# Forward scan blocks of a bidirectional mLSTM block ordered as one stretch, gates a tile early, weights loaded in parts

### What does this kernel compute?

```python
def reference(x, ...):
    u = rms_norm(x, norm_in_g)
    pool_x, pool_z, m_x, m_z = jnp.split(u @ w_in, 4, axis=-1)          # 4 x 1024 columns
    y_pool = pool_mixer(pool_x, pool_w, pool_scale) * silu(pool_z)      # window means 2/4/8/16, then a matmul by group
    y_m = mlstm_branch(m_x, ...) * silu(m_z)
    return rms_norm(x + concat([y_pool, y_m]) @ w_out, norm_out_g)

def mlstm_branch(u, ...):
    c = silu(centred_depthwise_conv(u, conv_w, conv_b))                 # 5 taps
    q, k, v = headwise(c, w_q), headwise(c, w_k), headwise(u, w_v)      # blocks of 4
    log_i, log_f = gates(concat([q, k, v]))                             # for each direction and head
    h = mlstm_chunkwise(q, k, v, log_i[0], log_f[0]) \
        + flip(mlstm_chunkwise(flip(q), flip(k), flip(v), ...))         # state C (256x256), n and m carried over 32 chunks
    return head_norm(h) * mh_norm_w + skip_w * c
```

### What does the change do?

The x statistics go one tile ahead instead of two, and the load of x stands one step earlier. For blocks 0 to 3 the transposes `ct` move from the head of the gate list to the values of their tile. The merge of blocks 4 to 7 is replaced by `scan_blocks()`: four queues (scan, filling work, gates, x) are interleaved by a target time, and a step whose estimated inputs are not there yet may be passed by one of another queue; gates of a block stand a quarter block ahead of its scan. The fill behind block 7 takes eight elements of the z and pool work of the next pair, whose remainder goes to tiles 31 and 30 of the backward scan. Four weight matrices are loaded by rows of 128, each part tied to a step of TensorE (`pace`); rows 4 to 8 of the output weights follow `mz` of pair 15. The semaphore counts of the consumers, changed to match, are left out here.

```diff
@@ -36,14 +36,34 @@
 def x_list(tiles):
     out = []
     for x in tiles:
-        ahead = [("xstat", x + 2)] if x + 2 < 32 and x not in (3, 4) else []
-        if x == 5:
-            out += [(1.0, [("xstat", 5)]), (1.0, [("xstat", 6)])]
         turn = [("xT", x), ("uTd" if x % 2 else "uTa", x)] if x < N_TPE else [("xtr", x)]
-        more = [("xdma", x + 3)] if 5 <= x + 3 < 32 else []
-        out.append((1.0, [("xn", x)] + ahead))
-        out.append((1.0, turn + more + ([("utst", x // 4)] if x % 4 == 3 and x >= 15 else [])))
+        out.append((1.0, ([("xstat", 5)] if x == 5 else []) + [("xn", x)] + ([("xdma", x + 3)] if 5 <= x + 3 < 32 else [])))
+        ahead = [("xstat", x + 1)] if x + 1 < 32 and x != 4 else []
+        out.append((1.0, turn + ahead + ([("utst", x // 4)] if x % 4 == 3 and x >= 15 else [])))
     return out
+
+
+def pace(name, i):
+
+    if name == "px":
+        return ("mx", 1 + i // 4, 1 + 2 * (i % 4))
+    if name == "pz":
+        return ("mx", 3 + i // 4, 1 + 2 * (i % 4))
+    if name == "mz":
+        return ("conv", 7, i)
+    return ("U", 0, 28 + i // 4, i % 4)
+
+
+WO_ROWS = (12, 13, 14, 15, 9, 10, 11, 0, 1, 2, 3)
+
+
+def paced(steps, names):
+
+    behind = {}
+    for name, n in names:
+        for i in range(n):
+            behind.setdefault(pace(name, i), []).append(("wld", name, i))
+    return [s for st in steps for s in [st] + behind.get(st, [])]
 
 
 def a_list(b):
@@ -57,7 +77,7 @@
         out.append((1.1, [("conv", 0, 7)]))
         return out
     for cc in range(8):
-        out.append((1.7, [("mx", b, cc)] + ([("wld", "mz")] if b == 7 and cc == 7 else [])))
+        out.append((1.7, [("mx", b, cc)]))
     for cc in range(8):
         out.append((1.1, [("conv", b, cc)]))
     if b >= 4:
@@ -69,7 +89,7 @@
 
 
 def kv_list(T):
-    return [(0.5, [("vt", T, 0)]), (0.5, [("vt", T, 1), ("va1", T)] + ([("vrst", T)] if T >= 16 else []))]
+    return [(0.5, ([("ct", T)] if T < 16 else []) + [("vt", T, 0)]), (0.5, [("vt", T, 1), ("va1", T)] + ([("vrst", T)] if T >= 16 else []))]
 
 
 def scan_list(d, T, kv=()):
@@ -98,7 +118,7 @@
 
 def b_list(b):
 
-    out = [(2.0, [("ct", T) for T in range(4 * b, 4 * b + 4)] + [("gate", b), ("gb1", b)]), (3.5, [("gexp", b), ("gln", b)])]
+    out = [(2.0, ([("ct", T) for T in range(4 * b, 4 * b + 4)] if b >= 4 else []) + [("gate", b), ("gb1", b)]), (3.5, [("gexp", b), ("gln", b)])]
     if b < 4:
         out += [(2.0, [("suf", b)]), (0.8, [("gc", b), ("gz", b)]), (1.0, [("gx", b)])]
         for T in range(4 * b, 4 * b + 4):
@@ -111,8 +131,6 @@
     out += kv_list(4 * b)
     for T in range(4 * b, 4 * b + 4):
         out += scan_list(0, T, kv_list(T + 1) if T % 4 != 3 else ())
-        if b == 7 and T < 31:
-            out.append((0.0, [("wld", "out", T - 28)]))
     return out
 
 
@@ -124,13 +142,112 @@
 
     first, second = px_elements(2 * p + 1), px_elements(2 * p) if p >= 8 else []
     if p == 15:
-        return first + second + [(1.75, [("mz", p, j)]) for j in range(4)]
+        return first + second + [(1.75, [("mz", p, j)] + ([("wld", "wo2")] if j == 3 else [])) for j in range(4)]
     out = first + [(1.75, [("pz", p + 1, 0)]), (1.75, [("pz", p + 1, 1)])]
     out += [(0.35, [("band", p + 1, 0)]), (1.75, [("pz", p + 1, 2)]), (0.35, [("band", p + 1, 1)]), (1.75, [("pz", p + 1, 3)])]
     if p == 7:
         return out + [(0.35, [("band", 8, 2)]), (0.35, [("band", 8, 3)])]
-    out += [(0.0, ([("wld", "out", 3)] if p == 14 else []) + [("ldu", p - 1)]), (0.35, [("band", p + 1, 2)]), second[0], (0.35, [("band", p + 1, 3)]), second[1]]
+    out += [(0.0, [("ldu", p - 1)]), (0.35, [("band", p + 1, 2)]), second[0], (0.35, [("band", p + 1, 3)]), second[1]]
     return out + [(1.75, [("mz", p, j)]) for j in range(4)]
+
+
+
+LENGTH = {"mx": 1.73, "conv": 1.08, "q": 0.25, "gate": 1.6, "gc": 0.7, "vt": 0.22, "S": 0.45, "B": 0.67, "U": 0.25,
+          "px": 1.73, "pz": 1.75, "mz": 1.75, "band": 0.35}
+
+
+def needs(st):
+
+    if st[0] == "mx":
+        b = st[1]
+        return [("xtr", min(4 * b + 4, 31))] + ([("vt", 4 * b - 5, 1), ("gate", b - 2)] if b >= 6 else [])
+    if st[0] == "conv" and st[1] >= 6:
+        return [("S", 0, 4 * st[1] - 5)]
+    if st[0] == "q" and st[1] >= 6:
+        return [("B", 0, 4 * st[1] - 5, 1)]
+    if st[0] == "gate":
+        return [("conv", st[1], 7)]
+    if st[0] == "ct":
+        return [("conv", st[1] // 4, 7)] + ([("U", 0, st[1] - 4, 3)] if st[1] >= 20 else [])
+    if st[0] == "px":
+        return [("conv", 7, 7)]
+    if st[0] == "mz":
+        return [("S", 0, 27)]
+    if st[0] == "band":
+        return [("B", 0, 27, 1)]
+    if st[0] == "S":
+        return [("q", st[2] // 4, 7)]
+    return []
+
+
+def scan_blocks():
+
+
+    def spread(start, length, elements):
+        total, at, out = sum(w for w, _ in elements), 0.0, []
+        for w, steps in elements:
+            out.append((start + length * at / total, steps))
+            at += w
+        return out
+
+    scan, gates, fill, tiles = [], [], [], []
+    for i in range(4):
+        b = 4 + i
+        gates += spread(i - 0.25, 0.2, [(1.0, [("ct", 4 * b + n) for n in range(3)] + [("gate", b), ("gb1", b)]), (1.0, [("gexp", b), ("gln", b)]),
+                                        (1.0, [("gc", b), ("gz", b)]), (1.0, [("gx", b)])])
+        elements = [(0.0, [("ct", 4 * b + 3)])] + kv_list(4 * b)
+        for T in range(4 * b, 4 * b + 4):
+            elements += scan_list(0, T, kv_list(T + 1) if T % 4 != 3 else ())
+        scan += spread(i, 1.0, elements)
+        if i < 3:
+            fill += spread(i - 0.2, 1.0, a_list(b + 1))
+        if i < 2:
+            tiles += spread(i - 0.2, 1.0, x_list([x for x in range(4 * b + 9, 4 * b + 13) if x < 32]))
+    fill += spread(2.8, 1.1, [(0.0, [("ldu", 14)])] + bulk_list(15)[:4] + bulk_list(14)[:8] + bulk_list(15)[4:])
+    out, placed, now, pd, bb, state = [], set(("xtr", x) for x in range(25)) | set(("vt", x, 1) for x in range(16)), 0.0, 0.0, 0.0, {}
+    placed |= set(("conv", 4, cc) for cc in range(8)) | set(("q", 4, cc) for cc in range(8))
+
+    def ready(st):
+        if st[0] == "U":
+            return max(pd, state.get(("vt", st[2]), 0.0))
+        if st[0] == "B":
+            return max(bb, state.get((0, st[2] - 1, 2 * st[3] + 1), 0.0), state.get(("vt", st[2]), 0.0), state.get(("S", st[2]), 0.0))
+        if st[0] == "gc":
+            return state.get(("gate", st[1]), 0.0)
+        if st[0] == "vt":
+            return state.get(("gc", st[1] // 4), 0.0)
+        return 0.0
+
+    def first(steps):
+        return next((st for st in steps if st[0] in LENGTH), None)
+
+    def allowed(steps):
+        return all(n in placed for st in steps for n in needs(st))
+
+    while scan or gates or fill or tiles:
+        heads = sorted((q[0][0], n) for n, q in enumerate((scan, fill, gates, tiles)) if q and allowed(q[0][1]))
+        n = heads[0][1]
+        queue = (scan, fill, gates, tiles)[n]
+        if n in (0, 2) and first(queue[0][1]) and ready(first(queue[0][1])) > now:
+            n = next((m for at, m in heads if m == 1 and at < heads[0][0] + 0.12 or m == 0 and n == 2 and not ready(first(scan[0][1]) or ("none",)) > now), n)
+        steps = (scan, fill, gates, tiles)[n].pop(0)[1]
+        for st in steps:
+            if st[0] in LENGTH:
+                now = max(now, ready(st)) + LENGTH[st[0]]
+            if st[0] == "U":
+                pd = now + 1.7
+                state[st[1:]] = now + 2.8
+            elif st[0] == "B":
+                bb = now + 2.4
+            elif st[0] == "vt" and st[2] == 1:
+                state["vt", st[1]] = now + 2.0
+            elif st[0] == "S":
+                state["S", st[2]] = now + 1.5
+            elif st[0] in ("gate", "gc"):
+                state[st] = now + (5.0 if st[0] == "gate" else 2.0)
+            placed.add(st)
+        out += steps
+    return out
 
 
 def fa_list(T):
@@ -150,30 +267,25 @@
     if b == 1:
         return [(1.5, [("aq", h), ("aqev", h)]) for h in range(2)] + [(0.5, [("ldpw",)])]
     if b == 2:
-        return [(1.0, [("pws", g)]) for g in range(4)] + [(1.0, [("pfold", i)]) for i in range(4)]
+        return [(1.0, [("pws", g)]) for g in range(4)]
     if b == 3:
-        return [(1.0, [("pfold", i)]) for i in range(4, 16)]
+        return [(1.0, [("pfold", i)]) for i in range(16)]
     return []
 
 
-WEIGHTS_AT = {2: [("wld", "pxT")], 4: [("wld", "pz")]}
-
-
 def order():
-    steps = [("xdma", x) for x in range(5)] + [("cd", 0), ("xstat", 0), ("cd", 1), ("xstat", 1), ("cd", 2)]
+    steps = [("xdma", x) for x in range(5)] + [("cd", 0), ("xstat", 0), ("cd", 1)]
     for x in range(5):
-        steps += [s for _, e in x_list([x]) for s in e] + {0: [("cd", 3)], 1: [("wld", "mx")], 2: [("cd", 4)]}.get(x, [])
-    for b in range(8):
-        steps += WEIGHTS_AT.get(b, [])
+        steps += [s for _, e in x_list([x]) for s in e] + {0: [("cd", 2)], 1: [("cd", 3)], 2: [("wld", "mx"), ("cd", 4)]}.get(x, [])
```

(66 more changed lines are left out.)

### What did one profiled run look like?

How to read it: one execution, slowest core, us unless ns; L and a number is a source line. 1 busy time by engine, 2 the same in 40 slices (tenths; PEclk the granted TensorE clock), 3 DMA queues, 4 the chain that set the end, 5 groups by cost and what they waited for, 6 DMA issues and landing times.

```text
span 852.9 us, 15697 instructions; the slowest of 8 cores (836.6 to 852.9 us)
## 1 busy us (share of the span) xinstructions
PE 685.4 (80%) x5000; PEld 417.2 (49%) x5000; DVE 422.7 (50%) x887; ACT 362.6 (43%) x662; POOL 199.0 (23%) x273
## 2 busy tenths in 40 slices
PE   0697975989487778778776698999999999999665
PEld 0364533645144434334344475666666666666532
DVE  3441422333065767646655353656555655555444
ACT  3353433555154763644634352333444443434421
POOL 6311101112012010000001023333333333333343
PEclk9998887999699999999979899999999999999978
DMA  8936794659747695383998865444534343444311
GB/s 202 157 93 124 154 183 110 104 146 142 164 144 194 181 257 138 121 239 110 226 207 166 208 131 133 147 132 103 163 114 140 126 147 121 139 131 139 118 34 74
DMA packets 114063, 124.96 MB, mean 147 GB/s; under 512 B 64752, under 2 KB 82928, under 8 KB 112960
## 3 DMA queue, kind: packets, MB, share of 16 engines
q1 hardware_dynamic: 104176, 111.08, 48.5%
q0 software_dynamic: 9808, 12.89, 10.8%
HBM read 83.18 MB, written 39.08 MB: 143 GB/s over the span
## 4 chain that ended last, share of the span: by engine, by line
PE 58%; issue 11%; DVE 11%; DMA 5%; ACT 5%; SPq 5%; POOL 3%; DVEq 1%; ACTq 0%; POOLq 0%
PE ps_mm L1464 12%; PE ps_mm L1252 9%; PE ps_mm L1421 8%; PE ps_mm L1268 6%; PE ps_mm L1409 6%; SPq L501 4%; DVE sb_cs L1137 3%; PE ps_pd L1373 3%; DMA sb_w_out<-w_out 2%; PE ps_bb L1360 2%; DMA sb_xt<-xl 2%; ACT sb_hn L974 2%; DVE sb_vaf L1080 1%; PE ps_bb L1357 1%; DVE sb_var L1084 1%
## 5 line engine op out<-in xcount | busy, mean ns | idle before, releaser
L1252 PE MATMUL ps_mm<-sb_ut,sb_w_mx 128*128 128x512 bf16 (+1 forms) x512 | 137.2, 421 | 11.1 <-DMA sb_ut<-sb_xn 5.9
L1137 DVE SCALAR_TENSOR_TENSOR sb_cs<-sb_cs,sb_gd,ps_pd 128x514 f32<-128x514 f32 x112 | 83.9, 749 | 33.4 <-PE ps_pd L1373 28.2
L922 ACT ACTIVATE sb_cb<-sb_cs,sb_gd 128x514 bf16<-128x514 f32 x120 | 85.7, 721 | 11.6 <-DVE sb_cs L1137 11.4
L1252 PEld LDWEIGHTS ps_mm<-sb_ut,sb_w_mx 128*128 128x128 bf16 x512 | 52.7, 106 | 75.0 <-issue 33.1
L867 ACT ACTIVATE sb_mxt<-ps_mm 128x512 bf16<-128x512 f32 (+1 forms) x64 | 37.7, 593 | 103.2 <-PE ps_mm L1252 102.7
L1268 PE MATMUL ps_mm<-sb_mxt,sb_cd 128*128 128x512 bf16 x320 | 79.4, 378 | 2.1 <-ACT sb_ctb L878 1.4
L684 POOL TENSOR_SCALAR sb_ssr<-sb_ssr 128x1 f32<-128x1 f32 x32 | 14.3, 448 | 240.9 <-ACT sb_junk L843 240.5
L940 ACT ACTIVATE sb_px<-ps_mm 128x512 bf16<-128x512 f32 x34 | 20.3, 597 | 105.9 <-PE ps_mm L1409 105.9
L788 POOL TENSOR_TENSOR sb_tt<-sb_tt,sb_c 128x1024 f32<-128x1024 f32 x15 | 31.9, 2127 | 141.6 <-DVE sb_tt L1177 141.6
L1464 PE MATMUL ps_mm<-sb_w_out,sb_ypt 128*128 128x512 bf16 x256 | 62.1, 386 | 2.9 <-DMA sb_w_out<-w_out 2.9
L1464 PE MATMUL ps_mm<-sb_w_out,sb_ym 128*128 128x512 bf16 x256 | 60.5, 379 | 1.6 <-POOL sb_ym L796 1.6
(11 more groups left out here) (155 smaller groups left out, 1171.7 us busy)
## 6 DMA issues: line engine op xcount, KB each, us to landing
sb_xt<-xl SPq DMA_DIRECT2D x32, 512.0 KB, 4.7
sb_oo<-xl SPq DMA_DIRECT2D x16, 512.0 KB, 6.8
out<-sb_oo SPq DMA_DIRECT2D x16, 512.0 KB, 2.9
HF_s<-sb_hf SPq DMA_DIRECT2D x14, 512.0 KB, 5.0
sb_hf<-HF_s SPq DMA_DIRECT2D x14, 512.0 KB, 7.6
VAR_s<-sb_var SPq DMA_DIRECT2D x16, 257.0 KB, 4.0
UT_s<-sb_ut SPq DMA_DIRECT2D x8, 512.0 KB, 5.1
C_s<-sb_ctb SPq DMA_DIRECT2D x4, 1024.0 KB, 7.6
```

Source lines behind the costliest of these rows:

```text
L922: e.activation(out=k.CB[T % 2][h][:, :, :], in_=k.CS[h][:, :, :], func=AF.Copy, scale=k.GD[:, T - 16, 4 * d + h:4 * d + h + 1]).then_inc(s ...
L1137: op = e.scalar_tensor_tensor(out=k.CS[h][:, :, :], in0=k.CS[h][:, :, :], scalar=scale, in1=k.PD[:, :, 0:257], op0=ALU.mult, op1=ALU.add)
L1252: op = e.matmul(ps[:, 0:n], lhsT=k.WMX[:, kc, cc * 128:(cc + 1) * 128], rhs=k.UT[b % 2][:, kc, 2:2 + n], start=(kc == 0), stop=(kc == 7))
```

### How long did it take before?

| | before |
|---|---|
| median of 3 runs | 854.51 us (854.39 to 855.01) |
| profiled execution, time | 853.94 us |
| profiled execution, span of the slowest core | 852.9 us |
| spans of the 8 cores | 836.6 to 852.9 us |
| TensorE busy | 685.4 us, 80% |
| VectorE busy | 422.7 us, 50% |
| ScalarE busy | 362.6 us, 43% |
| GpSimd busy | 199.0 us, 23% |
| DMA traffic | 124.96 MB, mean 147 GB/s |

### Did it help?

Slower: a run takes 2.1% more time than it did.

The changed kernel takes 871.96 us (median of 4 runs, 870.28 to 877.8); its ratio to the kernel before on the same chip is 1.0214, with a 95% interval of 1.0177 to 1.0251. It is slower by 2.1%, some 18 us. The profiled execution took 871.47 us, with a span of 870.4 us on its slowest core; the spans of the eight cores are 847.7 to 870.4 us. TensorE is busy for 678.4 us (78%), VectorE for 421.5, ScalarE for 363.6 and GpSimd for 206.7 us; 124.97 MB are moved at a mean of 144 GB/s. The C that is transposed is the convolution's output of a tile (`sb_ctb`), not the state; a block update needs it for all four tiles of its block.

The account below looks back on a forecast made before the run. Where the change acts, the prediction took TensorE to be bound by what it waits for. From 854.5 us, minus 18, 4, 10 and 3, plus 10, it came to about 830 us, range 808 to 851.

Parts of the forecast that it names:

- waits and clock in blocks 1 to 3: TensorE between 50 and 285 us: shortened waits, minus 18 us, and matmuls at the full clock, minus 4.
- the forward scan: From 285 to 480 us: 26 state updates wait 30.2 us for VectorE; early gates and more filling work save some 10.
- the output weights: They hold the chain 17.65 us at the forward scan's end; loading the last part earlier saves perhaps 3 us.
- small costs: More, smaller transfers from GpSimd's queue, each behind a wait, and the later statistics step give back perhaps 10 us.
- Most of the 34.5 us of waits: TensorE, 50 to 285 us: 29.2 us for suffix sums, 5.3 for transposed input; minus 18 after new small waits.
- Minus 4 for matmuls at full clock: TensorE between 50 and 285 us: matmuls that then run at the full clock save 4 us.
- The strongest way to slower: Wrong readiness estimates: TensorE waits 1.16 us at each of 60 forward updates, total some 870 us; slower had chance 0.14.
- The prediction left the backward scan as it is: The backward scan behind the forward scan, like the ramp and the tail, was to stay unchanged.

### Why was the prediction wrong?

The forecast was 830 us, by four terms: waits and clock in blocks 1 to 3 minus 22 us, the forward scan minus 10, the output weights minus 3, small costs plus 10. The kernel came out at 1.0214 of the time before, some 18 us slower.

**The main cause.** The change makes two moves in blocks 0 to 3 that each remove the same stall and together make a new one. The old stall: transposes of C, the convolution's output, held SyncE's queue and so a load of x; the statistics of that x tile came late, and the suffix sums of the gates, behind these statistics on GpSimd, kept the gate sums, matmuls of TensorE, waiting. The new x order (statistics one tile ahead, loads earlier) takes that late load out of the way: the gate sums' wait for the suffix sums falls from 28.7 to 2.0 us, means over the cores between 60 and 285 us, and is 2.0 us too when the x order is the only one of the two moves. The other move puts the transposes of C behind the gates. There, in three of the four blocks, the fourth one stands in SyncE's in-order queue behind the transpose and the store of an x tile, so that the block update, which needs all four, waits for that tile: 29.8 us in the same stretch, 0 before. In one block the fourth transpose was issued at 148.13 us, once the transpose of an x tile had landed, and the update started at 152.07 us after a wait of 12.02 us. With only the transposes of C put back to the head of the gate list, the kernel ran at 0.9868 (0.9783 to 0.9952) of the time before, 30 us faster than the whole change: no wait of the update for them was left, and the gate sums still waited 2.0 us. With only the x order put back it ran at 0.9804 (0.9701 to 0.9907). With both put back it ran at 1.0058 (1.0020 to 1.0095), with the old stall of 21.7 us. So neither move is bad; the pair is.

The new stall only takes the place of the old one, so the saving is gone; what makes the kernel slower than before, by the means over the cores, is the ramp (10.3 us), blocks 1 to 3 (3) and the handover to the backward scan (5.2), against 5.3 us won in the forward scan. These costs do not simply add: undoing any one of the x order, the transposes of C and the smaller weight loads takes back most of the 18 us or more than all of it.

**Point by point.**

- Most of the 34.5 us of waits are shortened, minus 18: this step failed. They were shortened, to 3.3 us on the profiled core. But the sum booked only small new waits against it, where one of the same size took their place. The queue's order in the diff would have shown it: with `ct` in the list of values, which is merged with the x list, transposes of x come between those of C, and all of them are one engine's steps. The prediction priced the transposes as a hindrance to x and never asked what x does to them. The saving itself was there: with the transposes of C put back, the way from the end of block 0 to the scan's second tile took 192.5 us instead of 220.2 before the change, more than the 22 us forecast.
- Minus 4 for matmuls at full clock: no gain is seen, as the idle time stayed. On the slowest cores the granted clock rose from 0.83 to 0.92 from 100 to 150 us, but fell from 0.97 to 0.91 and from 0.86 to 0.84 in the two stretches of 50 us behind; with the transposes of C put back it was 0.93, 1.00 and 0.97.
- A later statistics step and smaller transfers, plus 10: the size was right at the end of block 0, 10.3 us later, since ScalarE copies an even tile to its place before it takes the next tile's statistics (a copy at 24.35 us, the statistics at 25.27). But it is not additive: with the first five tiles alone as before, the kernel ran at 1.0171 (1.0116 to 1.0226), some 4 us less at the end, because the block updates then waited for the transposes of C anyway (34.6 us on the slowest core).
- The forward scan, minus 10: right in sign, half in size, and then given back. From the first state update of its second tile to the first update of the backward scan it took 200.4 us instead of 205.8. The prediction left the backward scan as it is, and so put the handover to it at nothing: from that update to the first output projection it took 31.6 us instead of 26.3, where the second backward tile waits 9.9 us for scores that had been stored and read back through memory. This belongs to the new order of the scan blocks with its shifted fill: with nothing else of the change left, the backward scan began 7.6 us earlier, the first output projection only 2.1 us earlier, and the time was 0.9991 (0.9960 to 1.0022) of that before.
- Output weights, minus 3: TensorE's wait for them, 2.9 us before, is gone, but the 9.9 us for the scores stands in its place, and the smaller loads that came with it cost time. With all weights loaded as before, the changed kernel ran at 1.0057 (1.0015 to 1.0100), 13 us faster; by the means over the cores 4.6 of 10.1 us came ahead of the scan's second tile, where the wait for the transposes of C fell from 29.8 to 19.3 us. Which of the four matrices matters was not tried. With x tiles and transposes as before, the parts cost some 6 us, give or take 4 (1.0058 against 0.9991).
- The strongest way to slower that was named, forward updates met too early, did not happen: their waits fell from 30.2 to 18.4 us (285 to 480 us and 285 to 500 us on the slowest cores). That its figure, some 870 us, is close to the measured time is chance.

What stays open is why the handover is longer. The smaller loads are not needed for it: with all weights loaded as before the second backward tile still waited 10.3 us for its scores. Two readings are left. The fill that was moved out of the first backward tiles may be missing there; or the last load of output weights (1280 KB) crowds the load of the scores, since it went out at 486.1 us, 13 us ahead of that load, which landed after 20.26 us, while before the change it went out at 500.25 us, behind the first load of scores (484.88 us), and no load of scores took over 8.8 us. In all seven kernels with the new scan blocks that last load stands 7 to 13 us ahead, and the load of the scores takes 20.2 to 23.7 us. Both readings fit these traces, and no run parted them.

### What carries over to other kernels?

When steps of several chains share an in-order queue, list that queue's order after the change and ask of each step what the one ahead of it waits for: moving a transfer "to where it is needed" puts it behind strangers. Two remedies for one stall are not additive, and can undo each other; time them apart before they go in together. A shorter stage pays only if the next handover is ready, so look for the first load of the next stage and what else is in its queue.

### What did the runs show of the hardware?

- A transpose by DMA holds SyncE's queue for longer than a plain load: 1.23 us at best, against 0.33 us for the issue of a 512 KB load, and 5.04 us for one in the changed kernel's stretch with a DMA share of 0.93. The Trainium skill, page "DMA: Bandwidth & Descriptors", section "Issuing engines are not separate DMA queues", says that the time to initiate a DMA is usually small beside the DMA itself. For these transposes that does not hold: one that took 1.39 us to issue landed 3.69 us after its issue began.
- A store of 128 KB, whose median landing is 3.8 us over the run, took 14.72 us among the weight loads at the end of the forward scan, and the load of scores that followed 20.26, while no load of scores took over 8.8 us in the kernel before. The Trainium skill, page "DMA: Bandwidth & Descriptors", section "Issuing engines are not separate DMA queues", says that DMAs of all issuing engines end on the same 16 DMA engines and interleave; the trace agrees: from 478 to 520 us, by the times of their packets, which can overlap, GpSimd's loads took 57.5% of the time of the 16 engines and SyncE's transfers 44.8%.
- The first block update after its wait of 12.02 us ran its 8 matmuls in 1.88 us at a granted clock of 0.50; the same 8 took 1.04 us at 1.00 where the transposes of C had been put back and TensorE came from work. That is what the lower of the two clock levels (1.2 GHz) costs right behind a stall. The Trainium skill, page "TensorE: Matmul & The Clock Gate", section "What's actually happening", has it that the slow clock is the default and activity releases it; the trace agrees, with a granted clock of 0.90 in the 6 us of work behind these matmuls.
